# Channel mixer of a hybrid encoder block: weight tiles of 256x1024 and of whole 128-row strips, groups taken in pairs

## Chip, cores and metric

The kernel runs on all 8 cores of one Trainium2 chip. The time is the device time in microseconds (us) of the slowest core; the cores exchange nothing, and each reads every weight itself. Lower is better.

## The reference

One encoder block for 512 tokens of width 2048. The attention half (adaLN modulation, forgetting attention and gated DeltaNet heads, output projection) is untouched by the change; the second half, the channel mixer, is what matters here:

```python
def conv_ffn(h, w_up, conv_w, conv_b, w_down):
    u = jnp.einsum("btd,df->btf", h, w_up)
    u = causal_dwconv(u, conv_w, conv_b)
    gate, val = jnp.split(u, 2, axis=-1)
    return jnp.einsum("btf,fd->btd", jax.nn.silu(gate) * val, w_down)
...
        h = modulate(rms_norm(x, norm_ffn_pre[l]), sh_f, sc_f)
        y = conv_ffn(h, w_up[l], ffn_conv_w[l], ffn_conv_b[l], w_down[l])
        x = x + ga_f[:, None, :] * rms_norm(y, norm_ffn_post[l])
```

w_up is 2048x11264 (5632 gate columns, then 5632 value columns), w_down is 5632x2048, the depthwise convolution has 3 taps, and everything is float32.

## The kernel before

**Division.** In the channel mixer a core owns 64 tokens and carries 2 more in front of them for the convolution (NT = 66). It therefore needs all of w_up and w_down: 88 tiles of w_up and 44 of w_down, each 1 MB (128 partitions x 2048 float32), 132 in all.

**Groups.** The 5632 hidden columns are NG = 11 groups j of 512. `ffn_order` (L349) lists the tiles: gate j (4 tiles), value j (4), then down j-1 (4), so the down-projection is one group behind. `w_of` (L325 to L345) says what a tile holds. A w_up tile is 512 rows x 512 columns and a w_down tile is 512 rows x 512 columns; either way a partition receives 4 runs of 512 floats, 2 KB each.

**Transfers.** The sync engine (SP) issues the tiles in order (L417) into a ring of 11 slots, 8 in `raw_ffn` and 3 in `raw`. From the twelfth tile on it first waits until the split of the tile 11 places earlier is done, both halves (L410, `lo_done`).

**The split.** The matmuls work on pairs of float32r numbers. Each tile is two parts of 128x1024. ScalarE (ACT) rounds a part into `w_hi` (L924, `hi`); VectorE (DVE) subtracts that from the raw part into `w_lo` (L1351, `lo`); for one part in eight (`on_pool`, L314: the second half of the tile with q = 1 of each kind) GpSimd (POOL) does the subtraction (L1339). `w_hi` and `w_lo` have room for N_PART = 4 parts, so `hi` of a part waits until TensorE (PE) has used the part 4 places earlier (semaphore `w_used`).

**Matmuls.** For gate and value PE runs `token_unit` (L464 to L477): per part two blocks of 128 rows, three matmuls each (hi by hi, lo by hi, hi by lo), so six per part, into one of the two PSUM banks `acc`. A finished bank is copied by ACT to `u_tok` (`evac_u`, L1208), transposed by PE (`turn_u`) to features on partitions, in bank G[4] for gate and `nb` for value, and convolved by DVE from there (`ffn_conv`, L1828): 12 instructions in a row, 4 blocks of 128x64 for each of 3 taps (L1839, L1841). ACT takes SiLU of the gate, DVE multiplies (`hidden`, L1852), ACT and DVE split the product (`hid_hi`, `hidden_lo`). `down` (L884) adds into the four banks G[0] to G[3]: per part two blocks, two matmuls each (L894, L895), with the split halves of 64 tokens side by side on 128 rows; bank q is complete after tile q of the last group.

**Order.** All engines run in program order, and what stands between two parts of the split is written by hand in the loops over `wn`: on ACT `evac_u` after part 3 of value (of the gate) and part 2 of down (of the value), on DVE the gate's convolution at part 3 of down and the value's at part 4 of the next gate, `hidden` at part 7 of gate, `hidden_lo` at part 3 of value. PE transposes the gate ahead of down and the value in the middle of it.

**The end.** ACT copies G[0] to G[3] (L1246), PE folds the token halves (L910), then come squares, the norm (two table loads), the gated residual and the store.

## Time and profile before

| | |
|---|---|
| median of 3 runs | 1407.75 us (1405.63 to 1458.26) |
| the profiled execution's own time | 1411.72 us |
| its span, slowest core (core 1) | 1409.9 us |
| spans of the 8 cores | 1389.8 to 1409.9 us |
| mean granted TensorE clock of the cores | 0.942 to 0.950 |
| busy on core 1: PE, DVE, ACT, POOL | 1189.3, 1016.3, 695.7, 226.3 us |
| moved by DMA | 326.86 MB, of which HBM read 325.31 MB |
| rounding on ACT (L924) of w_up and w_down tiles in raw_ffn | 192 parts, 1057 ns each |
| subtraction on DVE (L1351) from raw_ffn | 170 parts, 1301 ns each |

The span is from the first to the last instruction of one core; the execution's own time is 1.8 us more. Busy time is that of instructions, which on PE overlap, so that its share doesn't say how near PE is to its peak.

### The profile page before, as it was taken

The page shows a single profiled execution, that of the slowest core. Times are in us where ns is not written, and L with a number is a line of the kernel's source. Part 1 is how long each engine was busy: PE and PEld are TensorE (multiplying, and loading weights), DVE is VectorE, ACT ScalarE, POOL GpSimd, SP SyncE. Part 2 cuts the span into 40 slices and gives each one's busy share as a digit, 9 for nine tenths or more (in the row PEclk, how much of TensorE's full clock was granted, in tenths as well). Part 3 has the DMA queues.
Part 4 walks back from the last instruction along what each step waited for, and adds up shares of the span by engine and source line. Part 5 has one row for each costly group of instructions (what it writes and reads, how often), then busy time and mean ns, then how long its engine had stood idle before and what let it go on. Part 6 is the DMA issues. An engine that isn't in the chain of part 4 may idle for free. (4 is left out here: it accounts for less than half of the span.)

```text
span 1409.9 us, 15179 instructions; the slowest of 8 cores (1389.8 to 1409.9 us)
## 1 busy us (share of the span) xinstructions
PE 1189.3 (84%) x5630; PEld 843.2 (60%) x5630; DVE 1016.3 (72%) x1481; ACT 695.7 (49%) x882; POOL 226.3 (16%) x154
## 2 busy tenths in 40 slices
PE   0788698699898998898888899896899999887885
PEld 0233386477687887787777687654455555454453
DVE  0257757868766667756776778586799998878777
ACT  4231446554452433523222324575677777766665
POOL 2012400000033222213321100000022222211210
PEclk9888899899999999998999999997999999999998
DMA  9988678868833253355564886689999999999994
GB/s 239 294 257 266 203 241 274 231 184 257 228 110 98 88 157 90 97 163 181 156 210 120 237 267 214 208 267 313 317 316 315 319 307 319 316 319 308 323 313 152
DMA packets 210697, 326.86 MB, mean 232 GB/s; under 512 B 5586, under 2 KB 71298, under 8 KB 210046
## 3 DMA queue, kind: packets, MB, share of 16 engines
q1 hardware_dynamic: 208000, 316.06, 72.4%
q0 software_dynamic: 2016, 5.60, 2.3%
q10 hardware_dynamic: 608, 4.23, 0.9%
q8 instruction: 45, 0.74, 0.2%
q14 instruction: 28, 0.23, 0.1%
HBM read 325.31 MB, written 0.56 MB: 231 GB/s over the span
## 5 line engine op out<-in xcount | busy, mean ns | idle before, releaser
L1351 DVE TENSOR_TENSOR w_lo<-raw,w_hi 128x1024 fp32r<-128x1024 f32 x208 | 254.2, 1251 | 63.5 <-ACT w_hi L924 62.1
L924 ACT ACTIVATE w_hi<-raw 128x1024 fp32r<-128x1024 f32 x216 | 221.4, 1053 | 146.8 <-DMA raw<-w_in 88.0
L1351 DVE TENSOR_TENSOR w_lo<-raw_ffn,w_hi 128x1024 fp32r<-128x1024 f32 x170 | 214.8, 1301 | 46.8 <-ACT w_hi L924 46.5
L924 ACT ACTIVATE w_hi<-raw_ffn 128x1024 fp32r<-128x1024 f32 x192 | 199.2, 1057 | 95.6 <-PE acc L474 45.3
L1385 DVE SCALAR_TENSOR_TENSOR ada_acc<-raw,cond,ada_acc 128x512 f32<-128x512 f32 x275 | 221.4, 805 | 20.2 <-DMA raw<-w_ada 11.3
L449 PE MATMUL acc<-x_hi,w_hi 128*128 128x512 f32 x512 | 213.0, 416 | 2.1 <-ACT kv L1050 2.1
L451 PE MATMUL acc<-x_lo,w_hi 128*128 128x512 f32 x512 | 210.0, 410 | 0.0
L453 PE MATMUL acc<-x_hi,w_lo 128*128 128x512 f32 x512 | 208.9, 408 | 0.0
L470 PE MATMUL acc<-w_hi,h_hi 128*66 128x512 f32 x352 | 143.7, 408 | 33.0 <-DVE w_lo L1351 28.0
L472 PE MATMUL acc<-w_lo,h_hi 128*66 128x512 f32 x352 | 142.4, 405 | 0.0
L474 PE MATMUL acc<-w_hi,h_lo 128*66 128x512 f32 x352 | 142.1, 404 | 0.0
L1311 POOL TENSOR_TENSOR work<-work,cst 128x512 f32<-128x512 f32 x48 | 69.6, 1457 | 272.9 <-DVE work L1611 155.8
L449 PEld LDWEIGHTS acc<-x_hi,w_hi 128*128 128x128 f32 x512 | 99.0, 193 | 21.2 <-ACT kv L1050 2.3
L451 PEld LDWEIGHTS acc<-x_lo,w_hi 128*128 128x128 f32 x512 | 99.6, 195 | 19.1 <-issue 2.2
L453 PEld LDWEIGHTS acc<-x_hi,w_lo 128*128 128x128 f32 x512 | 99.2, 194 | 17.8 <-issue 0.2
L470 PEld LDWEIGHTS acc<-w_hi,h_hi 128*66 128x66 f32 x352 | 49.7, 141 | 82.9 <-DVE w_lo L1351 32.2
L894 PE MATMUL G<-w_hi,hid 128*128 128x512 f32 x176 | 78.2, 444 | 19.8 <-POOL w_lo L1339 13.4
L1339 POOL TENSOR_TENSOR w_lo<-raw_ffn,w_hi 128x1024 fp32r<-128x1024 f32 x22 | 57.8, 2627 | 225.4 <-ACT w_hi L924 225.4
L481 PE MATMUL G<-work 128*128 128x128 f32 x496 | 71.2, 290 | 22.9 <-issue 17.6
L481 PEld LDWEIGHTS G<-work 128*128 128x128 f32 x496 | 64.9, 203 | 29.5 <-issue 27.8
L1639 DVE TENSOR_TENSOR work<-work,G 128x256 f32<-128x256 f32 x40 | 16.8, 421 | 80.2 <-PE G L690 79.7
L519 PE MATMUL G<-raw,cond 128*1 128x512 f32 x80 | 46.2, 731 | 30.9 <-DMA raw<-w_ada 30.1
(290 smaller groups left out, 1756.5 us busy)
## 6 DMA issues: line engine op xcount, KB each, us to landing
raw<-w_ada SPq DMA_DIRECT2D x84, 1024.0 KB, 6.8
raw_ffn<-w_up SPq DMA_DIRECT2D x67, 1024.0 KB, 17.3
raw<-w_in SPq DMA_DIRECT2D x56, 1024.0 KB, 7.0
raw_ffn<-w_down SPq DMA_DIRECT2D x29, 1024.0 KB, 17.1
raw<-w_up SPq DMA_DIRECT2D x21, 1024.0 KB, 17.5
raw<-w_out SPq DMA_DIRECT2D x16, 1024.0 KB, 7.1
raw<-w_down SPq DMA_DIRECT2D x15, 1024.0 KB, 16.8
raw_early<-w_ada SPq DMA_DIRECT2D x12, 1024.0 KB, 17.5
```

The lines of the kernel that those rows point to most:

```text
L449: mm(acc[u % 2][:, :], hi[:, c], xs(x_hi, k), start=k == 0, stop=False)
L451: mm(acc[u % 2][:, :], hi[:, c], xs(x_lo, k), start=False, stop=False)
L453: last = mm(acc[u % 2][:, :], lo[:, c], xs(x_hi, k), start=False, stop=k == KB - 1)
L470: mm(dst, hi_of(k), hi, start=k == 0, stop=False)
L472: mm(dst, hi_of(k), lo, start=False, stop=False)
L474: last = mm(dst, lo_of(k), hi, start=False, stop=k == KB - 1)
L481: last = mm(out_[:, h * P:(h + 1) * P], lhs(h), rhs(h), start=True, stop=True)
L894: mm(G[q][:, :], lhs, part_at(w_hi, part)[:, c], start=j == 0 and kk == 0, stop=False)
L924: A(part_at(w_hi, part), src_of(part), ACT.Copy).then_inc(S["hi_ready"], 1)
L1311: TT(heads(Upb[l % 2]), heads(Up_t), over_heads(cs(C_MU + P * (l + 1))), ALU.mult).then_inc(S["upb_ready"], 1)
L1351: TT(part_at(w_lo, part), src_of(part), part_at(w_hi, part).bitcast(F32), ALU.subtract)\
L1385: ins = STT(total, src, cond[:, k:k + 1], total, ALU.mult, ALU.add)
```

## The change

**Pairs.** The 11 groups become NB = 6 blocks (`FBLK`): group 0 alone, then five pairs. A block has 4 or 8 tiles of each kind, and the down-projection is one block behind.

**Tiles.** In a pair a w_up tile is 256 rows x 1024 columns (a partition receives 2 runs of 4 KB), and every w_down tile is 128 whole rows (one run of 8 KB). The first block's eight w_up tiles keep their form. The number of tiles, parts and bytes is the same, and so are the ring of 11 slots and that of 4 parts. In the order of issue 16 tiles of w_up now alternate with 8 of w_down, instead of 8 with 4.

**Banks.** A part of a w_up tile is one block of 128 rows by 1024 columns: its six matmuls go to two banks, acc0 and acc1 for gate, `nb` and G4 for value. The transposes write back into the same banks, and the convolution reads them there; so `up` waits at its start until the convolution of the block before has read them (`conv_g_ready`, `conv_v_ready`). In `down` a part is half a row strip: its four matmuls go to G0 and G1, or to G2 and G3, and all four banks are complete only with the last strip. PE around the gate's transposes, in a group before (they stand between value and down; u_tok0 is the copy of gate, hid the hidden values that down multiplies by):

```order
L470 MATMUL acc1<-w_hi,h2_hi 66x512
L472 MATMUL acc1<-w_lo,h2_hi 66x512
L474 MATMUL acc1<-w_hi,h2_lo 66x512
L432 MATMUL G4<-cst,u_tok0 128x66 x4
L894 MATMUL G0<-w_hi,hid1 128x512
L895 MATMUL G0<-w_lo,hid1 128x512
```

and now, within value (gm_row holds the copy):

```order
L903 MATMUL G4<-w_hi,h2_hi 66x512
L904 MATMUL G4<-w_lo,h2_hi 66x512
L905 MATMUL G4<-w_hi,h2_lo 66x512
L444 MATMUL acc0<-cst,gm_row 128x66 x4
L444 MATMUL acc1<-cst,gm_row 128x66 x4
L903 MATMUL nb<-w_hi,h2_hi 66x512
```

The gate's transposes moved from between value and down to after part 4 of value, the value's from the middle of down to after its part 4 of 16; `u_tok` now lies in `gm_row`.

**Convolution.** `ffn_conv` is a generator. A pair has 24 instructions for gate and 24 for value, of the same kind and size as before, and they are issued 2 at a time (3 or 4 in places) after a `lo`: the gate's in parts 8 to 15 of value and 0 to 3 of down, the value's in parts 8 to 15 of down and 0 to 3 of the next gate. The wait between taps is on the semaphore `fconv_step`. `hidden` and `hidden_lo` work on 128x512, at parts 8 and 12 of gate. DVE in a group before (conv0 is the gate's, conv1 the value's):

```order
L1351 TENSOR_TENSOR w_lo<-raw,w_hi 128x1024 x5
L1839 TENSOR_SCALAR conv0<-G4,vec 128x64 x4
L1841 SCALAR_TENSOR_TENSOR conv0<-G4,vec,conv0 128x64 x8
L1351 TENSOR_TENSOR w_lo<-raw_ffn,w_hi 128x1024 x8
L1839 TENSOR_SCALAR conv1<-nb,vec 128x64 x4
L1841 SCALAR_TENSOR_TENSOR conv1<-nb,vec,conv1 128x64 x8
```

and now, in the second half of down and into the next gate:

```order
L1385 TENSOR_TENSOR w_lo<-raw,w_hi 128x1024
L1882 TENSOR_SCALAR conv1<-G4,vec 128x64 x2
L1385 TENSOR_TENSOR w_lo<-raw,w_hi 128x1024
L1882 TENSOR_SCALAR conv1<-G4,vec 128x64 x2
L1385 TENSOR_TENSOR w_lo<-raw,w_hi 128x1024
L1884 SCALAR_TENSOR_TENSOR conv1<-G4,vec,conv1 128x64 x2
L1385 TENSOR_TENSOR w_lo<-raw,w_hi 128x1024
L1884 SCALAR_TENSOR_TENSOR conv1<-G4,vec,conv1 128x64 x2
L1385 TENSOR_TENSOR w_lo<-raw_ffn,w_hi 128x1024
L1884 SCALAR_TENSOR_TENSOR conv1<-G4,vec,conv1 128x64 x4
```

Twelve instructions that stood together are now spread over some six parts. The rest of the diff, cut to its core:

```diff
+FBLK = [(0, 1)] + [(j, 2) for j in range(1, NG, 2)]
+NB = len(FBLK)
...
-        u_tok = [sb(f"u_tok{b}", 512, F32, ffm) for b in range(2)]
-        conv_t = [sb(f"conv{b}", GRP * OWN, F32, ffm) for b in range(2)]
-        hid = [sb(f"hid{b}", GRP * 2 * OWN, F32R, ffm) for b in range(2)]
-        hid_f = sb("hid_f", GRP * OWN, F32, ffm)
+        conv_t = [sb(f"conv{b}", 2 * GRP * OWN, F32, ffm) for b in range(2)]
+        hid = [sb(f"hid{b}", 2 * GRP * 2 * OWN, F32R, ffm) for b in range(2)]
+        hid_f = sb("hid_f", 2 * GRP * OWN, F32, ffm)
         y2 = sb("y2", D, F32, ffm)
         diag = y2
+        u_tok = [gm_row[:, 0:1024], gm_row[:, 1024:2048]]
...
-            return 2 * W_FFN + 16 <= part < 2 * N_W - 8 and part % 2 == 1 and ffn_load(part // 2)[2] == 1
+            return 2 * W_FFN + 16 <= part < 2 * N_W - 8 and part % 2 == 1 and ffn_load(part // 2)[2] % 4 == 1
...
-            kind, j, q = ffn_load(wn)
+            kind, p, q = ffn_load(wn)
+            j, n = FBLK[p]
             if kind == "down":
-                return w_down[j * 512:(j + 1) * 512, q * 512:(q + 1) * 512], 4
+                return w_down[j * 512 + q * P:j * 512 + (q + 1) * P, :], 1
             col = j * 512 + (FF if kind == "val" else 0)
-            return w_up[q * 512:(q + 1) * 512, col:col + 512], 4
+            rows = 512 // n
+            return w_up[q * rows:(q + 1) * rows, col:col + n * 512], rows // P
...
+        for p in range(NB + 1):
+            if p < NB:
+                ffn_order += [(kind, p, q) for kind in ("gate", "val") for q in range(4 * FBLK[p][1])]
+            if p:
+                ffn_order += [("down", p - 1, q) for q in range(4 * FBLK[p - 1][1])]
...
+        def up_bank(b, val):
+
+            return ((nb, G[4]) if val else (acc[0], acc[1]))[b]
...
-            for j in range(NG):
-                up("gate", j)
-                up("val", j)
-                turn_u(j, 0)
-                if j:
-                    down(j - 1, j)
-                else:
-                    turn_u(0, 1)
-            down(NG - 1)
+            def turn_u(p, val):
+
+                for b in range(FBLK[p][1]):
+                    pe.wait_ge(S["u_evac"], up_count(p, val) + b + 1)
+                    turn(up_bank(b, val), u_tok[val][:, b * 512:(b + 1) * 512], NT, NT).then_inc(S["u_turned"], 1)
+
+            def up(p, val):
+
+                n = FBLK[p][1]
+                if p:
+                    pe.wait_ge(S["conv_v_ready" if val else "conv_g_ready"], p)
+                for at in range(8 * n):
+                    part = 2 * ffn_first["val" if val else "gate", p] + at
+                    if val and at == (5 if p else 3):
+                        turn_u(p, 0)
+                    if at == 5 and p == 1 and not val:
+                        turn_u(0, 1)
+                    if not val and p == 0 and at % 2 == 0:
+                        pe.wait_ge(S["h2_ready"], at // 2 + 1)
+                    pe.wait_ge(*lo_done(part))
+                    for i in range(2):
+                        k, b = (at, i) if n == 2 else (2 * at + i, 0)
+                        dst = up_bank(b, val)[0:NT, :]
+                        hi, lo = (t[:, i * 512:(i + 1) * 512] for t in (part_at(w_hi, part), part_at(w_lo, part)))
+                        mm(dst, xt(h2_hi, k), hi, start=k == 0, stop=False)
+                        mm(dst, xt(h2_hi, k), lo, start=False, stop=False)
+                        last = mm(dst, xt(h2_lo, k), hi, start=False, stop=k == KB - 1)
+                    last.then_inc(S["w_used"], 1)
+
+            def down(p):
+
+                pe.wait_ge(S["hid_ready"], p + 1)
+                n = FBLK[p][1]
+                for at in range(8 * n):
+                    if at == 5 and p + 1 < NB:
+                        turn_u(p + 1, 1)
+                    part = 2 * ffn_first["down", p] + at
+                    kk, half = at // 2, at % 2
+                    lhs = hid[p % 2][:, kk * 2 * OWN:(kk + 1) * 2 * OWN]
+                    pe.wait_ge(*lo_done(part))
+                    for q in (2 * half, 2 * half + 1):
+                        c = slice((q % 2) * 512, (q % 2 + 1) * 512)
+                        mm(G[q][:, :], lhs, part_at(w_hi, part)[:, c], start=p == 0 and kk == 0, stop=False)
+                        last = mm(G[q][:, :], lhs, part_at(w_lo, part)[:, c], start=False,
+                                  stop=p == NB - 1 and kk == 4 * n - 1)
+                    last.then_inc(S["w_used"], 1)
+
+            for p in range(NB):
+                up(p, 0)
+                up(p, 1)
+                if p:
+                    down(p - 1)
+            down(NB - 1)
...
+                    if kind == "val" and p == 0:
+                        if at == 2:
+                            evac_u(0, 0, 0)
+                    elif at in (3, 4):
+                        if kind == "val":
+                            evac_u(p, 0, at - 3)
+                        elif kind == "down" and p + 1 < NB:
+                            evac_u(p + 1, 1, at - 3)
+                        elif kind == "gate" and p == 1:
+                            evac_u(0, 1, at - 3)
+                    if kind == "gate" and p == 1:
+                        if at == 9:
+                            silu_g(0)
+                        if at == 15:
+                            hid_hi(0)
+                    if kind == "gate" and p >= 2 and at == 10:
+                        hid_hi(p - 1)
+                    if kind == "down" and p + 1 < NB and at == 7:
+                        silu_g(p + 1)
+                    if kind == "down" and p == NB - 2 and at == 14:
+                        hid_hi(NB - 1)
...
-                act.wait_ge(S["w_used"], 2 * (ffn_first["down", NG - 1] + q + 1))
+                act.wait_ge(S["w_used"], 2 * N_W - 1 + q // 2)
...
+            def ffn_conv(p, val):
+
+                nonlocal fconv_rounds
+                j0, n = FBLK[p]
+                dst = conv_t[val]
+                if p:
+                    v.wait_ge(S["hid_f_ready"], p)
+                for half in range(n):
+                    bank = up_bank(half, val)
+                    v.wait_ge(S["u_turned"], up_count(p, val) + half + 1)
+                    for r in range(FCONV):
+                        if r:
+                            v.wait_ge(S["fconv_step"], fconv_rounds)
+                        for b in range(GRP):
+                            col = V_FCONV + FB * val + GRP * (j0 + half) + b
+                            wt = [vec[:, col + P * i:col + P * i + 1] for i in range(4)]
+                            d = dst[:, (half * GRP + b) * OWN:(half * GRP + b + 1) * OWN]
+                            s_ = bank[:, b * NT + HALO - r:b * NT + NT - r]
+                            if r == 0:
+                                ins = TS(d, s_, wt[2], wt[3], ALU.mult, ALU.add)
+                            else:
+                                ins = STT(d, s_, wt[2 - r], d, ALU.mult, ALU.add)
+                            if b < GRP - 1:
+                                pass
+                            elif r < FCONV - 1:
+                                ins.then_inc(S["fconv_step"], 1)
+                                fconv_rounds += 1
+                            elif half == n - 1:
+                                ins.then_inc(S["conv_v_ready" if val else "conv_g_ready"], 1)
+                            yield
...
+            g_conv, v_conv = [[ffn_conv(p, val) for p in range(NB)] for val in range(2)]
...
-                    if kind == "down" and at == 3 and j + 1 < NG:
-                        ffn_conv(j + 1, 0)
-                    if kind == "gate" and j >= 1:
-                        if at == 4:
-                            if j == 1:
-                                ffn_conv(0, 0)
-                            ffn_conv(j - 1, 1)
-                        elif at == 7:
-                            hidden(j - 1)
-                    if kind == "val" and j >= 1 and at == 3:
-                        hidden_lo(j - 1)
-                    if kind == "down" and j == NG - 2 and at == 5:
-                        ffn_conv(NG - 1, 1)
-                        hidden(NG - 1)
-                    if kind == "down" and j == NG - 2 and at == 7:
-                        hidden_lo(NG - 1)
...
+                    if kind == "val" and p == 0 and at == 7:
+                        run(g_conv[0], 4)
+                    if kind == "gate" and p == 1:
+                        if at < 2:
+                            run(g_conv[0], 4)
+                        elif 8 <= at < 14:
+                            run(v_conv[0], 2)
+                        elif at == 14:
+                            hidden(0)
+                    elif kind == "gate" and p == 2:
+                        if at < 8:
+                            run(v_conv[1], 3)
+                    elif kind == "gate" and p > 2 and at < 4:
+                        run(v_conv[p - 1], 2)
+                    if kind == "gate" and p >= 2:
+                        if at == 8:
+                            hidden(p - 1)
+                        elif at == 12:
+                            hidden_lo(p - 1)
+                    if kind == "val" and p == 1 and at == 1:
+                        hidden_lo(0)
+                    if kind == "val" and p and at >= 8:
+                        run(g_conv[p], 2)
+                    if kind == "down" and p + 1 < NB:
+                        if at < 4:
+                            run(g_conv[p + 1], 2)
+                        elif p + 1 == NB - 1 and 7 <= at < 13:
+                            run(v_conv[p + 1], 4)
+                        elif p and p + 1 < NB - 1 and at >= 8:
+                            run(v_conv[p + 1], 2)
+                    if kind == "down" and p == NB - 2:
+                        if at == 13:
+                            hidden(NB - 1)
+                        elif at == 15:
+                            hidden_lo(NB - 1)
```

## Rows read from the trace of the kernel before

**Rows 1.** Windows of core 1 (us busy and count of each engine, granted clock, DMA share, GB/s).

```profile
950.00:1000.00 50.00, 37.73 (x171) 25.76 (x170) 36.41 (x56) 32.53 (x45) 0.00 (x0) 0.80 1.00 314
...
1051.00:1183.60 132.60, 119.36 (x504) 71.89 (x505) 122.90 (x175) 98.27 (x104) 29.84 (x11) 0.97 1.00 314
1183.60:1392.60 209.00, 174.56 (x712) 103.79 (x710) 170.65 (x257) 138.12 (x150) 38.30 (x15) 0.97 0.98 312
```

**Rows 2.** Windows of core 1, rounding on ACT alone (L924).

```profile
981.20:1051.00 69.80, 46.13 (x45) 0.94 1.00 316
1051.00:1183.60 132.60, 91.84 (x89) 0.97 1.00 314
```

**Rows 3.** Waits, 985 to 1183 us (total, times, longest).

```profile
ACT w_hi L924 <- PE acc L474: 43.3, 70, 4.6
```

**Rows 4.** Waits, 1190 to 1383 us.

```profile
ACT w_hi L924 <- DMA raw_ffn<-w_up: 23.7, 19, 1.7
```

**Rows 5.** ACT in order of time, first tiles of the mixer.

```profile
954.32 2.01 ACT L924 ACTIVATE w_hi<-raw_ffn 128x1024 fp32r<-128x1024 f32 x2 [1.53 <-DMA raw_ffn<-w_up]
...
981.19 1.06 ACT L924 ACTIVATE w_hi<-raw_ffn 128x1024 fp32r<-128x1024 f32 x1 [0.79 <-PE acc L474]
```

**Rows 6.** ACT in order of time, one group.

```profile
1147.10 4.33 ACT L924 ACTIVATE w_hi<-raw_ffn 128x1024 fp32r<-128x1024 f32 x4 [0.17 <-PE G L895]
...
1157.82 1.06 ACT L924 ACTIVATE w_hi<-raw_ffn 128x1024 fp32r<-128x1024 f32 x1 [0.32 <-PE acc L474]
1161.78 1.06 ACT L924 ACTIVATE w_hi<-raw_ffn 128x1024 fp32r<-128x1024 f32 x1 [2.91 <-PE acc L474]
...
1171.34 1.06 ACT L924 ACTIVATE w_hi<-raw 128x1024 fp32r<-128x1024 f32 x1 [0.32 <-PE acc L474]
1172.75 1.06 ACT L924 ACTIVATE w_hi<-raw 128x1024 fp32r<-128x1024 f32 x1 [0.35 <-PE acc L474]
...
1183.57 3.18 ACT L924 ACTIVATE w_hi<-raw_ffn 128x1024 fp32r<-128x1024 f32 x3 [0.17 <-PE G L895]
```

**Rows 7.** DVE in order of time, the same group.

```profile
1146.66 5.76 DVE L1351 TENSOR_TENSOR w_lo<-raw_ffn,w_hi 128x1024 fp32r<-128x1024 f32 x5
1153.05 2.72 DVE L1351 TENSOR_TENSOR w_lo<-raw_ffn,w_hi 128x1024 fp32r<-128x1024 f32 x1 [0.64 <-ACT w_hi L924]
1155.69 1.09 DVE L1839 TENSOR_SCALAR conv<-nb,vec 128x64 f32<-128x64 f32 x4
1156.82 1.75 DVE L1841 SCALAR_TENSOR_TENSOR conv<-nb,vec,conv 128x64 f32<-128x64 f32 x8
```

**Rows 8.** PE in order of time, around the stall of the same group.

```profile
1159.75 0.44 PE L470 MATMUL acc<-w_hi,h_hi 128*66 128x512 f32 x1 [2.03 <-DVE w_lo L1351]
...
1160.27 0.39 PE L474 MATMUL acc<-w_hi,h_lo 128*66 128x512 f32 x1
1160.50 0.40 PE L470 MATMUL acc<-w_hi,h_hi 128*66 128x512 f32 x1
...
1162.33 0.63 PE L474 MATMUL acc<-w_hi,h_lo 128*66 128x512 f32 x1
1162.76 0.63 PE L470 MATMUL acc<-w_hi,h_hi 128*66 128x512 f32 x1
```

**Rows 9.** Subtraction on DVE alone (L1351), windows of core 1.

```profile
1051.00:1183.00 132.00, 100.74 (x78) 0.97 1.00 314
```

**Rows 10.** DMA queues, 1190 to 1383 us (packets, MB, share of 16 engines).

```profile
q1 hardware_dynamic: 30615, 60.80, 100.0%
```

**Rows 11.** DMA queues, 10 to 20 us; q10 carries the 8 KB rows of x.

```profile
q10 hardware_dynamic: 316, 2.32, 69.0%
q0 software_dynamic: 318, 0.44, 16.4%
```

**Rows 12.** ACT in order of time, the end.

```profile
1390.56 2.96 ACT L924 ACTIVATE w_hi<-raw 128x1024 fp32r<-128x1024 f32 x3 [0.50 <-PE G L895]
...
1396.43 0.60 ACT L1246 ACTIVATE y<-G 128x512 f32<-128x512 f32 x1 [1.46 <-PE G L895]
```

More of the change, by code:

```diff
@@ L251, in build @@
             wo_evac r1_ready x1_ready x1_ss x1_sum xs_ready h2_t h2_f h2_hi_done h2_ready
-            u_evac u_turned conv_g_ready conv_v_ready silu_ready hid_f_ready hid_hi_ready hid_ready
+            u_evac u_turned fconv_step conv_g_ready conv_v_ready silu_ready hid_f_ready hid_hi_ready hid_ready
             y2_evac fold_done y2_ss y2_sum r3_ready fin_ready out_stored
@@ L865, in _ @@
                     last.then_inc(S["h2_t"], 1)
-            def up(kind, j):
-                u = U_FFN + 2 * j + (kind == "val")
-                stream = token_unit(u, ffn_first[kind, j], lambda k: xt(h2_hi, k), lambda k: xt(h2_lo, k), NT)
-                for k4 in range(4):
-                    if u == U_FFN:
-                        pe.wait_ge(S["h2_ready"], k4 + 1)
-                    run(stream, 12)
-            def turn_u(j, val):
-                pe.wait_ge(S["u_evac"], 2 * j + val + 1)
-                if j:
-                    pe.wait_ge(S["conv_v_ready" if val else "conv_g_ready"], j)
-                turn(nb if val else G[4], u_tok[val], NT, NT).then_inc(S["u_turned"], 1)
@@ L882, in down @@
-            def down(j, between=None):
-                pe.wait_ge(S["hid_ready"], j + 1)
-                for q in range(4):
-                    if q == 2 and between is not None:
-                        turn_u(between, 1)
-                    for kk in range(4):
-                        part = 2 * (ffn_first["down", j] + q) + kk // 2
-                        if kk % 2 == 0:
-                            pe.wait_ge(*lo_done(part))
-                        c = slice((kk % 2) * 512, (kk % 2 + 1) * 512)
-                        lhs = hid[j % 2][:, kk * 2 * OWN:(kk + 1) * 2 * OWN]
-                        mm(G[q][:, :], lhs, part_at(w_hi, part)[:, c], start=j == 0 and kk == 0, stop=False)
-                        last = mm(G[q][:, :], lhs, part_at(w_lo, part)[:, c], start=False, stop=j == NG - 1 and kk == 3)
-                        if kk % 2:
-                            last.then_inc(S["w_used"], 1)
@@ L1847, in hidden @@
[L1847 to L1858 removed]
+            fconv_rounds = 0
@@ new lines, in hidden, with hidden_lo @@
+            def hidden(p):
+                v.wait_ge(S["silu_ready"], p + 1)
+                v.wait_ge(S["conv_v_ready"], p + 1)
+                if p:
+                    v.wait_ge(S["hid_ready"], p)
+                c = slice(0, FBLK[p][1] * GRP * OWN)
+                TT(hid_f[:, c], conv_t[0][:, c], conv_t[1][:, c], ALU.mult).then_inc(S["hid_f_ready"], 1)
+            def hidden_lo(p):
+                v.wait_ge(S["hid_hi_ready"], p + 1)
+                n = FBLK[p][1]
+                h4 = hid[p % 2][:, 0:n * GRP * 2 * OWN].rearrange("p (k two t) -> p k two t", k=n * GRP, two=2)
+                TT(h4[:, :, 1, :], hid_f[:, 0:n * GRP * OWN].rearrange("p (k t) -> p k t", k=n * GRP),
+                   h4[:, :, 0, :].bitcast(F32), ALU.subtract).then_inc(S["hid_ready"], 1)
```

102 lines of the change are left out of this document (28 added, 74 removed).

## The prediction

> **What bounds the kernel now.** I read the windows of the slowest core first. From 950 us on the DMA engines are busy all the time (share 1.00, 314 to 316 GB/s) while PE, DVE and ACT all leave gaps [rows 1, 10], so one would call the whole channel mixer bound by DMA. The waits say that this holds for only half of it. Up to 1183 us ACT, which begins the work on every part, waits for PE to give a place in the ring of four parts back, 43.3 us in 70 waits [rows 3]; from 1190 us on it waits for tiles to land [rows 4]. The reader is to see two runners: the transfers start at 944 us, the first tile is rounded at 954.3, but the third only at 981.2, because its place in `w_hi` is released by PE, which first had to finish the output projection and the norm between the halves [rows 5]. The engines then run behind a stock of landed tiles and use it up.
>
> Their own pace: 45 roundings begin or end from 981.2 to 1051.0 us, 44 of them whole, so 22 tiles, and tile 24 (counted from 0) begins at 1051.0. In the next 132.6 us 88 whole parts follow, 44 tiles, 3.01 us each [rows 2]. The pace of the DMA: 60.80 MB in 193 us is 315 GB/s, 3.33 us for a tile of 1.049 MB [rows 10]. From the first landing at 954.3 the last of 132 tiles lands at 954.3 + 131 x 3.33 = 1390.5 us, and the last three roundings in fact begin at 1390.6 [rows 12]. So two limits lie close together: the DMA at 1390, and the engines, had they never waited for it, at 1051.0 + 107 x 3.01 = 1373. A change that only speeds up the DMA is worth 17 to 18 us at most, one that only speeds up the engines nothing. This one touches both.
>
> **The change part by part, first the DMA.** The bytes are the same; the runs grow from 2 KB to 4 KB (80 w_up tiles) and 8 KB (44 w_down tiles). The only long runs in this trace that come through a hardware queue are the 8 KB rows of x: in the stretch from 10 to 20 us their queue moved 2.32 MB with 69.0% of the engines' time, which is 2.32 MB in 6.9 us, 336 GB/s [rows 11], 3.12 us a tile. With 315 GB/s for 2 KB, one engine spends 104 ns on a run of 2 KB and 390 ns on one of 8 KB; a line through these is about 8.6 ns a run and the rest by bytes, so 4 KB takes some 199 ns, 329 GB/s, 3.19 us a tile. That is an estimate. The other end: the POOL queue in the same stretch, with small and mixed runs, got 0.44 MB out of 16.4%, 268 GB/s, 3.91 us a tile [rows 11]; I take the value next to the hardware queue's row and keep this one for the range. Landing of the last tile: 954.3 + 7 x 3.33 + 80 x 3.19 + 44 x 3.12 = 1370.1 us, 20.4 earlier than 1390.5.
>
> The Trainium skill (DMA: Bandwidth & Descriptors, Specifications) puts the smallest transfer at line rate at 512 B. By that rule 2 KB runs are already at line rate and nothing is gained here: the last tile would still land at 1390. The row on q10 speaks for a gain of 7%, but it is a short stretch with three queues mixed, so the rule is one of the rivals.
>
> **The engines.** One group before (12 tiles): gate takes 10.7 us on ACT (1147.10 to 1157.82), value 14.9 (to 1172.75), down 10.8 (to 1183.57), together 36.5 [rows 6]. What each engine needs: PE issues six matmuls 0.23 us apart for a part [rows 8], and ACT's starts are 1.41 us apart where nothing else interferes [rows 6]. DVE needs 1.15 us for a part (five in 5.76) and 2.84 for a convolution of twelve (1.09 + 1.75), 0.24 each [rows 7]. Value takes 14.9 instead of 8 x 1.41 = 11.3 because the twelve instructions stand together: PE runs dry for 2.03 us and afterwards issues its matmuls 0.43 us apart instead of 0.23 for some eight of them, the lower of the clock's two levels (1.2 GHz instead of 2.4) after the pause [rows 8]. That clump is what the weaving removes.
>
> A POOL subtraction beside a DVE one makes the latter 2.72 us instead of 1.2, so costs 1.5 at most [rows 7]; over the whole stretch 78 subtractions took 1.29 us each, 0.08 over 1.21, or 6 us for 11 of POOL, 0.6 each [rows 1, 9]. Before, one in three stood under the gate's convolution; now all stand beside subtractions and small pieces of convolution. I keep 0.6 to 1.5 for each, two per section.
>
> A pair now has three sections of 16 parts, and in each the slower engine sets the pace:
> gate: PE 16 x 1.41 = 22.6; DVE 14 x 1.15 + 8 x 0.24 + `hidden` and `hidden_lo` at half a subtraction each 1.2 + POOL 1.2 to 3.0 = 20.4 to 22.2. So 22.6.
> value: PE 22.6 and eight transposes, at most 8 x 0.23 = 1.8, taken as 1.0; DVE 16.1 + 16 x 0.24 + 1.2 to 3.0 = 21.1 to 22.9. So 23.6.
> down: DVE 16.1 + 24 x 0.24 + 1.2 to 3.0 = 23.1 to 24.9; PE 16 x 4 x 0.23 = 14.7 and the transposes.
> Together 69.3 to 71.1 us for 24 tiles, 2.89 to 2.96; with a little unevenness left I take 2.95 instead of 3.01. The engines would then begin the last tile at 1051.0 + 107 x 2.95 = 1366.7 us, 3.4 ahead of the DMA. So the DMA still sets the end, by little, and in the last ten tiles both do.
>
> **Waits and moved steps.** PE now waits for `conv_g_ready` and `conv_v_ready` ahead of each gate and value; behind it stand all matmuls of the block, and ACT and DVE behind those. The gate's convolution ends at part 3 of down, 12 parts (some 17 us) before the next gate: nothing. Only block 1 is tight: the gate's convolution of block 0 ends in DVE's order after two parts of gate 1, 2 x 1.15 + 8 x 0.24 = 4.2 us of DVE work after the last part of value 0, so 0 to 4.2 us once; the stock of landed tiles covers it, as the DMA is then 20 us ahead. On ACT the copies moved by one part, and two now stand where one stood, for twice the parts: the same work. SP's queue has the same 132 issues behind the same waits. I add 2 us for the two runners catching each other near the end.
>
> The tail: before, bank q of down was complete tile by tile and only the last of four copies (0.60 us) stood after PE's end [rows 12]. Now G2 and G3 are complete only with the last part, so two copies stand there: +0.6.
>
> Sum: -20.4 + 2.0 + 0.6 = -17.8 us on the profiled execution's 1411.7, giving 1393.9. That execution was 0.28% above the median of the runs, so on the median's scale 1393.9 x 1407.75 / 1411.72 = **1390**.
>
> **The rivals.**
> The engines stay slow: small convolution pieces between subtractions, each with its own wait and beside POOL, cost more than in a row, and the pace becomes 3.10. Then 1051.0 + 107 x 3.10 = 1382.7, the engines are the bound, 7.9 us before the 1390.6 of now, less 0.6 for the tail: 1400. For it: DVE was already busy 122.9 of 132.6 us [rows 1]. Against: in up sections PE is the slower one and hides them.
> Long runs are no faster: 1390.3 and the tail, 1408. For it: 2 KB is not short, and the whole chip may have its ceiling at these 315 GB/s. Against: q10's row.
> Both limits give way: the engines reach 2.89 and the DMA over 340 GB/s (124 tiles in 1360.2 - 977.6 us), so that it doesn't hold them. Then 1051.0 + 107 x 2.89 = 1360.2, 30 us less, and with the tail 1378. The Trainium skill (HBM Reference, Specifications (TRN2)) gives each core of a pair some 358 GB/s, which would allow it, 2.93 us a tile; no stretch of the mixer here shows more than 316.
> Slower than before: the granted clock. In the stretch from 950 to 1000 us it was 0.80, and 0.97 later [rows 1]. The new order keeps PE in up sections as the bound for 46.2 of 70 us, so what the clock loses is lost at once: at 0.80 these take 56.0 us, a pair 80.4, a tile 3.35; the last tile begins at 1409.5, 18.9 us later than now, and the time is 1427. It costs time against before once the clock is under some 0.86 in the mixer. For it: each pause drops the level [rows 8], and at each POOL part in down PE may pause. Against: the largest pause, the one behind the clump, goes.
>
> **How the numbers follow.** The forecast (1384 to 1396) 0.47; engines slow 0.20; no faster runs 0.11; both give way 0.13; clock or a slow form of the long runs (268 GB/s would put the last tile at 954.3 + 23.3 + 124 x 3.91 = 1462, 72 us later) 0.09. 2% is 28 us, about what a measurement of this kernel can tell from no change: faster than 1379.6 needs nearly all of "both give way", 0.14; slower than 1435.9 needs a clock under 0.78 or a slow DMA, 0.07; the rest, 0.79, is within. The range goes from 1375 to 1412.
>
> **What would show it.** The stretch from 1190 us: about 329 GB/s in w_up and 336 in w_down, where 315 stood; 315 again would make the DMA term wrong, 350 too. ACT's waits for DMA should be small until about 1340. The pause of 2 us on PE in each group and the matmuls 0.43 apart behind it should be gone, and from tile 24 on a tile should take 2.9 to 3.0 us; over 3.1 makes the sections wrong. The clock should stay near 0.97, and the last rounding should begin near 1372.

## The result, and the profile after

Median of four runs each: 1396.97 us (1389.03 to 1403.83) after, 1408.53 us before. The ratio is 0.9886, with a 95% interval from 0.9848 to 0.9923; the prediction's was 1390 / 1407.75 = 0.9874. So a gain of 0.8 to 1.5%, inside 2%. The ratio leaves out the one execution of before that fell in a slower state (1458.26 us). It is not the quotient of the medians: without that execution this is 1396.97 / 1407.75 = 0.9923, a gain of 10.8 us and the upper end of the interval. The size of the gain is thus less sure in whole times than in the stretch read below.

The slowest core of the profiled execution, and the group of DVE that the change touches most (busy and mean ns, then idle before it):

```profile
span 1402.0 us, 15103 instructions; the slowest of 8 cores (1370.8 to 1402.0 us)
...
L1385 DVE TENSOR_TENSOR w_lo<-raw_ffn,w_hi 128x1024 fp32r<-128x1024 f32 x170 | 239.4, 1431 | 22.5 <-ACT w_hi L948 21.4
```

One core's span is a poor measure here: it holds everything ahead of the mixer, and that varies more than the gain. The first eight tiles are issued at these times, on the slowest core after and on the slowest before (SP in order of time):

```profile
952.97 19.56 SPq L429 DMA_DIRECT2D raw_ffn<-w_up  x8
```

```profile
943.98 19.90 SPq L417 DMA_DIRECT2D raw_ffn<-w_up  x8
```

From there to the core's last instruction is what I call the mixer's stretch: 1402.0 - 953.0 = 449.0 us after, 1409.9 - 944.0 = 465.9 before. Over all eight cores it is 444.9 to 449.1 (median 446.6) after and 462.9 to 466.9 (463.9) before: 17.3 us less, and the two don't overlap (one profiled execution each), while its start lies anywhere from 926 to 953 us. All experiments below are read by this stretch, worked out in the same way from their traces, with the median of eight cores.

Windows of core 5 after (us, then busy and count of PE, PE's loads, DVE, ACT, POOL, then clock, DMA share, GB/s):

```profile
1056.60:1200.00 143.40, 128.60 (x538) 77.67 (x536) 135.98 (x190) 104.47 (x108) 29.88 (x12) 0.96 1.00 333
1200.00:1354.00 154.00, 138.57 (x580) 86.59 (x580) 145.65 (x203) 111.77 (x115) 30.21 (x12) 0.96 1.00 334
```

The DMA engines are still always busy, but move 333 to 334 GB/s where 314 and 312 stood [rows 1]. PE and DVE are both busier: 0.90 and 0.95 of the window, against 0.84 and 0.82 in the second one of before. The granted clock stayed. What ACT waits for has turned over. From 1190 to 1370 us (total, times, longest) its longest waits, and one of PE's, are:

```profile
ACT w_hi L948 <- PE G L922: 21.2, 19, 3.5
...
PE G L921 <- DVE w_lo L1385: 16.1, 14, 2.5
ACT w_hi L948 <- PE acc L905: 15.0, 30, 2.3
```

In the same stretch of before ACT waited 23.7 us for tiles to land [rows 4]; now no wait of ACT for a tile is among the leading ones. The tiles lie there and the engines are late. The DMA of core 5 from 1362 to 1382 us, in 40 slices of 0.5 us, and ACT at the end:

```profile
DMA  9999999999999998840000000000000000000000
```

```profile
1379.08 6.03 ACT L948 ACTIVATE w_hi<-raw 128x1024 fp32r<-128x1024 f32 x6
1387.40 2.22 ACT L1280 ACTIVATE y<-G 128x512 f32<-128x512 f32 x4 [2.28 <-PE G L922]
```

The last tile has landed by 1371.8 us, and its first part is rounded at 1382.9 (the fifth of the six roundings). Over the eight cores, medians from the stretch's start, the last tile landed at 444.8 and was taken (its rounding began) at 445.4 us before; now it lands at 422.5 and is taken at 427.5. So the transfers gained 22.3 us, 4.4 of them went to the engines' lateness, and the tail behind the last tile grew from 18.4 to 19.1: -22.3 + 4.4 + 0.7 = -17.2, against the 17.3 of the two medians.

### The profile page after: what moved, and what is told of

Read it like the earlier page. It is cut to its first block and busy times, and to the rows that moved or that the text cites. A ratio compares the mean times of both kernels' runs of the same rounds, so it can differ in the third digit from the quotient of the medians.

```text
span 1402.0 us, 15103 instructions; the slowest of 8 cores (1370.8 to 1402.0 us)
## 1 busy us (share of the span) xinstructions
PE 1199.1 (86%) x5630; PEld 855.3 (61%) x5630; DVE 1036.2 (74%) x1471; ACT 694.4 (50%) x872; POOL 220.7 (16%) x154
## 5 line engine op out<-in xcount | busy, mean ns | idle before, releaser
L1385 DVE TENSOR_TENSOR w_lo<-raw,w_hi 128x1024 fp32r<-128x1024 f32 x208 | 259.0, 1269 | 56.9 <-ACT w_hi L948 56.1
L1385 DVE TENSOR_TENSOR w_lo<-raw_ffn,w_hi 128x1024 fp32r<-128x1024 f32 x170 | 239.4, 1431 | 22.5 <-ACT w_hi L948 21.4
L463 PEld LDWEIGHTS acc<-x_lo,w_hi 128*128 128x128 f32 x512 | 100.1, 196 | 19.1 <-issue 2.2
L921 PE MATMUL G<-w_hi,hid 128*128 128x512 f32 x176 | 82.6, 469 | 26.2 <-DVE w_lo L1385 25.4
L493 PE MATMUL G<-work 128*128 128x128 f32 x496 | 71.8, 291 | 23.8 <-issue 18.6
L903 PE MATMUL acc<-w_hi,h_hi 128*66 128x512 f32 x176 | 71.3, 405 | 12.2 <-DVE w_lo L1385 9.4
L922 PE MATMUL G<-w_lo,hid 128*128 128x512 f32 x176 | 78.0, 443 | 0.0
L904 PE MATMUL acc<-w_lo,h_hi 128*66 128x512 f32 x176 | 70.2, 399 | 0.0
L905 PE MATMUL acc<-w_hi,h_lo 128*66 128x512 f32 x176 | 69.8, 396 | 0.0
## 6 DMA issues: line engine op xcount, KB each, us to landing
raw_ffn<-w_up SPq DMA_DIRECT2D x63, 1024.0 KB, 15.5
```

Source lines behind the costliest of these rows:

```text
L463: mm(acc[u % 2][:, :], hi[:, c], xs(x_lo, k), start=False, stop=False)
L493: last = mm(out_[:, h * P:(h + 1) * P], lhs(h), rhs(h), start=True, stop=True)
L903: mm(dst, xt(h2_hi, k), hi, start=k == 0, stop=False)
L904: mm(dst, xt(h2_hi, k), lo, start=False, stop=False)
L905: last = mm(dst, xt(h2_lo, k), hi, start=False, stop=k == KB - 1)
L921: mm(G[q][:, :], lhs, part_at(w_hi, part)[:, c], start=p == 0 and kk == 0, stop=False)
```

## The experiments

### What the gain comes from

Edit of e1 in the changed kernel; e5 has the w_up half of it alone, e6 the w_down half. The order of pairs, waits, weaving and POOL parts stay; a tile is again 512x512 with runs of 2 KB, and with it the order in which PE's matmuls go over the banks, which follows the tile's form, goes back (cut here):

```
-            rows = 512 // n
-            return w_up[q * rows:(q + 1) * rows, col:col + n * 512], rows // P
+            col += q // 4 * 512
+            return w_up[q % 4 * 512:(q % 4 + 1) * 512, col:col + 512], 4
...
-                return w_down[j * 512 + q * P:j * 512 + (q + 1) * P, :], 1
+                j += q // 4
+                return w_down[j * 512:(j + 1) * 512, q % 4 * 512:(q % 4 + 1) * 512], 4
```

> The changed kernel with its 124 long-run tiles cut as before (512 rows x 512 columns, 2 KB runs), in the new order of groups, banks and convolution. Mixer stretch here means: from the issue of the first w_up tile to the core's last instruction; it was 462.9 to 466.8 us on the eight cores before and 444.9 to 449.0 after. Theory (the gain is the DMA's, from the length of the runs): a tile takes 3.33 us again, 315 GB/s, ACT waits for DMA from about 1200 us on, mixer stretch 463 to 467 us, ratio to the kernel before 0.998 to 1.003. Rival (the gain comes from banks, pairs and weaving): DMA rate is beside the point, mixer stretch 447 to 452, ratio about 0.99.

> The changed kernel with only its w_up tiles cut into 2 KB runs (512 x 512), w_down still in 8 KB runs. Theory (time goes by the runs' length, tile by tile): w_up about 3.34 us a tile, w_down 3.07; 124 tiles cost 80 x 0.15 = 12 us more than in the changed kernel, where the DMA could have ended the mixer stretch at 440 to 442 us; so 452 to 456 us. Rival (only the whole mix or the order counts): as the changed kernel, 446, or as with all runs short, 459 to 462.

> The changed kernel with only its w_down tiles cut into 2 KB runs (512 x 512), w_up in 4 KB runs. Theory: w_down about 3.24 us a tile instead of 3.07, 44 x 0.17 = 7 us more of DMA: mixer stretch 447 to 450 us, as DMA and engines are then level. Rival (the 8 KB runs alone carry the gain): 456 to 462 us.

Windows 1190 to 1340 us, with the columns as above: first the changed kernel, then e1, e5, e6, each on its slowest core, but e1 on core 4, whose clock was as elsewhere.

```profile
1190.00:1340.00 150.00, 135.27 (x574) 82.73 (x572) 142.41 (x197) 110.55 (x114) 30.18 (x12) 0.98 1.00 334
```

```profile
1190.00:1340.00 150.00, 129.23 (x533) 71.93 (x532) 123.89 (x178) 99.32 (x104) 29.14 (x12) 1.00 1.01 317
```

```profile
1190.00:1340.00 150.00, 131.50 (x548) 78.17 (x546) 135.46 (x185) 103.11 (x108) 31.13 (x12) 0.98 1.00 323
```

```profile
1190.00:1340.00 150.00, 132.84 (x555) 80.14 (x556) 137.19 (x191) 104.84 (x110) 30.71 (x12) 0.98 1.00 327
```

| kernel | stretch, us | us a tile landed | w_up | w_down | ratio of the whole time |
|---|---|---|---|---|---|
| before | 463.9 | 3.32 | 3.38 | 3.24 | |
| changed | 446.6 | 3.14 | 3.19 | 3.07 | 0.9886 [0.9848, 0.9923] |
| e1, both short | 462.1 | 3.30 | 3.34 | 3.24 | 1.0005 [0.9973, 1.0037] |
| e5, w_up short | 453.0 | 3.24 | 3.33 | 3.08 | |
| e6, w_down short | 450.2 | 3.22 | 3.22 | 3.23 | |

In whole times short runs bring back all of the gain (1.0005), with the rest of the change in place. In the stretch it is 15.5 of the 17.3 us, but four cores of e1's profiled execution had a granted clock of 0.85 to 0.86; the four at 0.93 to 0.95 show 458.8 to 461.3, median 460.5, so 13.9 of the 17.3. The other 3.4 us stay open. On core 4 ACT waits for tiles again (1190 to 1360 us):

```profile
ACT w_hi L949 <- DMA raw_ffn<-w_up: 21.2, 17, 1.9
```

Either kind of tile gets faster by its own longer runs, whatever the other kind does: w_up by 0.14 us a tile in 4 KB runs, w_down by 0.16 in 8 KB runs. But 3.19 against 3.07 is not the price of 4 KB against 8: with 2 KB runs for both, w_down tiles land 0.10 to 0.14 us closer together than w_up tiles too. Windows that lie wholly within one kind, core 5 of the changed kernel, first w_up in 4 KB runs, then w_down in 8 KB runs, are within 2% of each other:

```profile
1221.00:1268.00 47.00, 45.22 (x201) 26.44 (x200) 43.20 (x55) 34.47 (x36) 10.17 (x4) 1.00 1.00 331
1272.00:1294.00 22.00, 18.48 (x73) 12.69 (x74) 22.00 (x39) 15.02 (x16) 3.77 (x2) 0.92 1.00 336
```

So most of the gain comes with the step from 2 to 4 KB. A tile's form in memory (how many rows it spans) changes together with its run length in every one of these runs, so the two are not told apart. e5 and e6 rest on one execution each, so there the stretch and the tile columns speak.

In e4 (the kernel before) and in e9 to e12 (the changed one) the DMA is taken out as a limit: from the twelfth tile on only the first half of each tile is loaded, and the engines work on all of it as ever, so the output is not the reference's:

```
+                if n >= N_RAW_FFN:
+                    dst, src = dst[:, 0:2, :], src[:, 0:2, :]
...
+                if n >= N_RAW_FFN:
+                    if blocks == 1:
+                        dst, src = dst[:, :, 0:1024], src[:, :, 0:1024]
+                    else:
+                        dst, src = dst[:, 0:blocks // 2, :], src[:, 0:blocks // 2, :]
```

> The kernel before, in which from the twelfth tile of the mixer on only the first two of four runs of each tile are loaded: half the bytes, so that the DMA is no limit (the other half of each slot keeps older data, so the output is not the reference's). Theory (engines' pace was never the problem and equals that of the changed kernel): 1051.0 + 107 x 3.0 = 1372, so the mixer stretch is 444 to 450 us, ratio 0.985 to 0.990, as with the changed kernel. Rival (the old order is the slower one once the DMA is out of the way): pace 3.1, mixer stretch 456 to 460, ratio 0.995.

The kernel before, at half the bytes, takes 445.5 us (ratio 0.9882, 0.9845 to 0.9918), with 3.00 us a tile from tile 24 to 124. That is the engines' own limit in the old order; the prediction had read 3.01. It is also, within 1 us, what the changed kernel takes.

### What sets the end now

> The changed kernel with half the bytes of each tile from the twelfth tile of the mixer on, so that the DMA is no limit (output not the reference's). Theory (its engines, not the DMA, set its end): tiles 24 to 124 at 3.05 to 3.08 us as in the changed kernel, mixer stretch 444 to 448 us. Rival (both limits interlock, the prediction's 2 us): 2 to 5 us less.

Half the bytes save the changed kernel nothing: 445.8 us against 446.6. So its engines set the end, and their limit in the new order is the one that the old order already had (445.5).

Three edits look at why. e8 and e3 let `on_pool` return False, in the kernel before and in the changed one; e2 puts the convolution back in clumps of twelve, at parts 3 and 11 of a section (counted from 0), which are the parts that POOL subtracts; e7 does both. The clump:

```
-                    elif kind == "gate" and p > 2 and at < 4:
-                        run(v_conv[p - 1], 2)
+                    elif kind == "gate" and p > 2 and at == 3:
+                        run(v_conv[p - 1], 12)
...
-                    if kind == "val" and p and at >= 8:
-                        run(g_conv[p], 2)
+                    if kind == "val" and p and at == 11:
+                        run(g_conv[p], 12)
```

> The changed kernel with its convolutions no longer woven: the same instructions in clumps of 12, four clumps to a pair, at the parts 3 and 11 that POOL subtracts. Theory (weaving is worth nothing, as a steady group took 2.98 us a tile before and 2.99 after): mixer stretch 443 to 450 us, ratio 0.986 to 0.990. Rival (the prediction's own term: a clump lets PE run dry for 2 us and costs 1.7 us): four clumps in each of five pairs, 34 us less what DVE gains, so a pace of 3.1 to 3.2 us a tile, mixer stretch 460 to 475, ratio 1.00 to 1.01.

> The changed kernel with all subtractions on DVE, none on POOL. Theory (in the trace of the changed kernel the DVE subtraction beside each POOL one takes 2.9 to 3.0 us instead of 1.2, so POOL takes 1.15 us off DVE and costs it 1.75): DVE saves 0.6 us for each of 30 POOL parts, and PE's pauses of 2.1 us in down go; pace 2.85 to 2.92 us a tile, then the DMA (3.12 us a tile) is the bound: mixer stretch 436 to 440 us, ratio 0.979 to 0.984. Rival (POOL relieves the busiest engine): DVE gains 30 x 1.15 us of work, mixer stretch 450 to 465, ratio 0.99 to 1.00.

> The changed kernel with both edits that helped the engines: convolutions in clumps of 12 and no subtraction on POOL. Theory (the DMA at 3.14 us a tile was already the bound in each of the two alone from about 1200 us on): mixer stretch 439 to 442 us, as without POOL alone; ratio 0.981 to 0.986. Rival (the engines still set the end, and the edits add up): 432 to 437 us.

> The kernel before with all subtractions on DVE. Theory (there the DMA at 3.33 us a tile sets the end, whatever the engines do): mixer stretch 461 to 465 us, ratio 0.997 to 1.002. Rival (POOL contention costs the kernel before as well): 450 to 456 us, ratio 0.98 to 0.99.

At full bytes: e2 444.2 us (0.9861 [0.9825, 0.9897]), e3 440.1 (0.9885 [0.9834, 0.9937]), e7 446.0 (0.9871 [0.9828, 0.9914]), e8 462.8 (0.9986 [0.9955, 1.0017]). POOL's parts are worth nothing to the kernel before, whose end the DMA sets. Taken out of the changed kernel they give 6.5 us back, and ACT waits for tiles again (e3, waits 1190 to 1360 us):

```profile
ACT w_hi L948 <- DMA raw_ffn<-w_up: 28.8, 25, 2.1
```

That was read as "POOL costs, so take it away everywhere", and e7 was to reach 439 to 442. It took 446.0, and its rival failed as well: without POOL the clumps are worse than the weaving (446.0 against 440.1), with POOL better (444.2 against 446.6). The two edits don't add up. At full bytes the DMA can cut such differences off, so the four kernels were taken at half the bytes.

> As the run with half the bytes, and no subtraction on POOL: the engines' own pace without POOL. Theory (a POOL part costs DVE 1.75 us and saves 1.15): 0.6 x 6 parts = 3.6 us per pair of DVE time, most of it in down, and the 2 us pauses of PE go: tiles 24 to 124 at 2.90 to 2.97 us, mixer stretch 428 to 436 us. Rival (DVE isn't the bound in most sections): above 3.0, stretch 440 or more.

> As before it, and the convolutions in clumps of 12: what weaving is worth when POOL is silent and the DMA no limit. Theory (weaving hides DVE's small instructions in sections where PE is the slower engine, a clump can't be hidden by a ring of four parts): the clumped form is slower, by 1 to 1.7 us per clump, tiles 24 to 124 at 3.1 us or more. Rival (weaving is worth nothing in itself): within 0.02 us a tile of the woven form.

> The changed kernel with half the bytes from the twelfth tile on and the convolutions in clumps of 12, POOL subtracting as in the changed kernel: the fourth corner, beside the changed kernel (445.8 us of mixer stretch with half the bytes), without POOL (427.8), clumped and without POOL (443.6). Theory (a clump of 12 lies at the part that POOL subtracts, and a convolution reads PSUM and is not slowed by POOL, so POOL's subtraction runs under it; in the woven form it runs beside a DVE subtraction and slows that): steady pairs at 68 to 69 us, mixer stretch 427 to 433 us. Rival (POOL costs 18 us and clumps 16 us, and the two add up): 455 to 462 us.

| stretch at half the bytes, us | with POOL parts | without |
|---|---|---|
| woven | 445.8 (e9) | 427.8 (e10) |
| in clumps | 423.6 (e12) | 443.6 (e11) |

ACT's roundings alone from 1060 to 1340 us (busy, count, clock, DMA share, GB/s), in the order e9, e10, e11, e12:

```profile
1060.00:1340.00 280.00, 193.56 (x185) 0.96 0.57 174
```

```profile
1060.00:1340.00 280.00, 204.81 (x195) 1.00 0.61 183
```

```profile
1060.00:1340.00 280.00, 193.90 (x186) 0.97 0.57 174
```

```profile
1060.00:1340.00 280.00, 207.32 (x198) 0.99 0.61 184
```

Two roundings are a tile, so 3.03, 2.87, 3.01 and 2.83 us a tile. The cross is large: POOL's parts cost 18.0 us beside woven convolution and save 20.0 beside clumps. e12 was expected between 427 and 433; the direction was right and the gain larger. A clump without POOL was expected to cost 1 to 1.7 us; 15.8 us over 20 clumps is 0.8. By section of a steady pair, from the starts of ACT's roundings, medians of eight cores:

| us | gate | value | down | pair |
|---|---|---|---|---|
| e9, woven, POOL | 23.9 | 22.7 | 25.0 | 71.6 |
| e10, woven, no POOL | 23.9 | 22.7 | 21.9 | 68.5 |
| e12, clumps, POOL | 22.3 | 22.7 | 21.2 | 66.2 |
| e11, clumps, no POOL | 23.4 | 23.8 | 24.5 | 71.6 |

In the woven order POOL's parts cost nothing in a steady gate or value section and 3.1 us in each down section; the down sections of the whole mixer hold 16.4 of the 18.0 us. What they cost there stands in the order of time. The changed kernel, core 5, around two POOL parts of a down section: DVE, then POOL, then PE.

```profile
1196.15 1.21 DVE L1385 TENSOR_TENSOR w_lo<-raw_ffn,w_hi 128x1024 fp32r<-128x1024 f32 x1
...
1197.67 3.00 DVE L1385 TENSOR_TENSOR w_lo<-raw_ffn,w_hi 128x1024 fp32r<-128x1024 f32 x1
1200.60 0.85 DVE L1884 SCALAR_TENSOR_TENSOR conv<-acc,vec,conv 128x64 f32<-128x64 f32 x4
...
1209.20 2.89 DVE L1385 TENSOR_TENSOR w_lo<-raw_ffn,w_hi 128x1024 fp32r<-128x1024 f32 x1
```

```profile
1197.20 2.40 POOL L1373 TENSOR_TENSOR w_lo<-raw_ffn,w_hi 128x1024 fp32r<-128x1024 f32 x1 [8.75 <-ACT w_hi L948]
1208.48 2.52 POOL L1373 TENSOR_TENSOR w_lo<-raw_ffn,w_hi 128x1024 fp32r<-128x1024 f32 x1 [8.88 <-ACT w_hi L948]
```

```profile
1200.73 0.50 PE L921 MATMUL G<-w_hi,hid 128*128 128x512 f32 x1 [2.12 <-DVE w_lo L1385]
...
1212.14 0.50 PE L921 MATMUL G<-w_hi,hid 128*128 128x512 f32 x1 [2.13 <-DVE w_lo L1385]
```

POOL ends at 1199.60 and 1211.00 us, and the subtraction that DVE began meanwhile ends at 1200.67 and 1212.09, 1.07 and 1.09 later: about the time that it needs alone (1.15). So DVE does not run slowly beside POOL, it stands until POOL is done. It is so at all 30 POOL parts of this core: the subtraction begun beside POOL's ended 1.08 to 1.09 us after it, and took 2.68 us in the mean (2.11 to 3.40), by when it began. A POOL part takes some 1.2 us of work from DVE and makes it stand for 1.5 in the mean. At the two shown it stands for 1.7 to 1.8, both parts come out late, and PE pauses for 2.1 us. e12, core 0, DVE and then POOL, with the convolution where POOL subtracts:

```profile
1185.97 1.09 DVE L1888 TENSOR_SCALAR conv<-nb,vec 128x64 f32<-128x64 f32 x4
1187.10 1.75 DVE L1890 SCALAR_TENSOR_TENSOR conv<-nb,vec,conv 128x64 f32<-128x64 f32 x8
1188.77 6.89 DVE L1391 TENSOR_TENSOR w_lo<-raw,w_hi 128x1024 fp32r<-128x1024 f32 x6
```

```profile
1185.13 3.16 POOL L1379 TENSOR_TENSOR w_lo<-raw_ffn,w_hi 128x1024 fp32r<-128x1024 f32 x1 [7.23 <-ACT w_hi L954]
```

From 1186.0 to 1188.3 both run, and the twelve pieces of convolution take 1.09 + 1.75 us, the same as on their own [rows 7]: they read `nb` in PSUM and, beside the columns of weights, at most one operand in SBUF; the subtraction reads two in SBUF. The Trainium skill (SBUF — State Buffer, SBUF: two separate sides) says it of the machine: DVE, in an operation with two inputs in SBUF, and GpSimd, reading SBUF, hold their shared pair of ports as an exclusive lock, and the later one is blocked for the whole operation. The trace agrees: POOL began first at both parts, and DVE ended 1.07 and 1.09 us after it. What a clump costs where POOL does not subtract beside it shows in e11, core 6, DVE and then PE:

```profile
1192.72 1.09 DVE L1888 TENSOR_SCALAR conv<-acc,vec 128x64 f32<-128x64 f32 x4
1193.85 1.76 DVE L1890 SCALAR_TENSOR_TENSOR conv<-acc,vec,conv 128x64 f32<-128x64 f32 x8
1195.53 3.48 DVE L1391 TENSOR_TENSOR w_lo<-raw_ffn,w_hi 128x1024 fp32r<-128x1024 f32 x3
```

```profile
1196.80 0.50 PE L927 MATMUL G<-w_hi,hid 128*128 128x512 f32 x1 [2.68 <-DVE w_lo L1391]
```

No part is finished while the twelve pieces run, and PE stands for 2.7 us; in e12 POOL finishes one meanwhile. In these readings the cause is seen at single instructions. That they make up all of the 18 and 20 us is inferred from the four kernels and their sections; the pauses were not added up one by one.

## Why the prediction came out as it did

The time holds in part by luck: the engines were not where the sum had them, and what they lost was nearly covered by what the transfers gained beyond their term.

**The DMA term** (-20.4 us) was right in kind and nearly in size: -22.3. It rested on a line through one short stretch of 8 KB rows, which gave 329 GB/s for 4 KB and 336 for 8 KB; the windows within one kind show 331 and 336. The rival "long runs are no faster", with the 512 B of the Trainium skill (DMA: Bandwidth & Descriptors, Specifications) as its rule, is refuted by e1: with eight cores streaming, 2 KB runs move 317 GB/s and the mix of 4 and 8 KB 334.

**The engines' pace** is the step that failed. The sum left tile 24 at its old time and put 2.95 us a tile behind it, and so the engines 3.4 us ahead of the DMA at the last tile. They were 5.0 behind, at 3.07 from tile 24 to 124. The steady pair was near: gate 23.9, value 22.7, down 25.0, together 71.6 or 2.98 a tile, where 69.3 to 71.1 was worked out. Most of the miss lies in the sections that don't follow the pattern, and these were put at the pattern's pace: on core 0 14.0 us for the four tiles of the first down, 25.6 for the gate behind it, 26.1 for the next down and 29.1 for the last woven down, together 8.4 above the steady ones. Another error helped: tile 24 began 102.3 us into the stretch, 3.7 earlier than before (106.0, medians of eight cores), where the sum had put nothing for it.

Within the pair, gate was worked out at PE's 22.6 and took 23.9, with POOL's parts or without (e10). Value was worked out at 23.6 and took 22.7. Down took 25.0, where 23.1 to 24.9 was worked out, and 21.9 without POOL. The price of a POOL part, 0.6 to 1.5 us of DVE's time, held at its upper end (1.5). What the section's count in busy times could not show is who waits: each of the two POOL parts of a down section also made PE pause for 2.1 us or more. e10 shows the size: without POOL the same order runs at 2.92.

**The removed clump** was overpriced. The group that was read takes 36.5 us, but in the trace of before the groups of the stretch it was taken from alternate between 36.4 and 35.2 (starts of ACT's roundings), so two of them take 71.6, the same as a pair now. The pause of 2.03 us on PE [rows 8] stands in each of them, while the granted clock went to its lower level behind it only in every second one. These are the value sections of two groups of before, core 1, the second with the drop:

```profile
1122.50:1136.10 13.60, 11.46 (x50) 6.61 (x50) 12.72 (x15) 9.28 (x10) 2.94 (x1) 1.00 1.00 320
1157.80:1172.70 14.90, 12.95 (x49) 7.48 (x50) 12.57 (x16) 9.28 (x10) 2.41 (x1) 0.89 1.01 328
```

PE paused for 2.05 us in the first as well (at 1124.6 us), so "each pause drops the level" is not what the trace shows. The pause behind the clump is gone, but e2 and e12 say that the clump had been covering the POOL part. The pause moved; it did not go.

**The interlock** was put at 2 us, the two runners meeting near the end; the engines' lateness was worth 4.4. The tail was put at +0.6 and measured +0.7. With the DMA's 22.3 for 20.4 the two errors nearly cancel: -17.8 forecast, -17.2 found in the stretch. In whole times the median lies 7 us above the 1390 and 1 us above the band of 1384 to 1396 that had the largest chance, inside the range.

**The granted clock** stayed (0.933 to 0.948 over the cores, 0.96 in the mixer), so the slower rival had nothing to stand on here. The rival "both give way" asked for engines at 2.89 us a tile; e12 has them at 2.84, but at full bytes (e2) the transfers hold it at 3.14.

**A better version** by the stretch is e3, the changed kernel without POOL parts, 6.5 us less than the changed one. In whole times the changed kernel, e2, e3 and e7 can't be told apart; their intervals overlap. e3's ratio was expected at 0.979 to 0.984 and came out at 0.9885. There the transfers are the bound again: e3's last tile lands at 422 us, as the changed kernel's does, and is taken at once. e2's engines are faster than e3's at half the bytes, but at full bytes it takes the last tile 3 us after e3 does. Up to tile 120 it follows the transfers as e3 does (both tiles begin 390 us into the stretch) and loses this in the last twelve tiles; why is not shown.

## What to carry to other kernels

Before a term is taken from a helper engine, look in the order of time at what the main engine does beside it: an offloaded subtraction was a gain under twelve pieces of convolution; beside another subtraction it gave nothing in gate and value and cost 3 us in each down section. Price the sections that break the pattern one by one. Where two limits lie within some 1% of the whole time, take one away (here: half the bytes) to read the other; busy shares don't give it. And with a start of the stage that wanders by 27 us between cores, measure the stretch that the change touches, on all cores.

## What was not expected of the hardware

Once the other core of its pair had finished, a core's transfers ran faster. The DMA view of core 5 after, from 1350 to 1372 us in slices of 0.55 us, and of core 4 from 1344 to 1364 in slices of 0.5:

```profile
GB/s 328 343 283 343 298 283 432 432 432 387 447 432 447 417 402 447 432 447 402 417 432 417 462 372 432 402 462 372 432 432 447 387 402 432 447 402 357 238 30 0
```

```profile
GB/s 410 328 328 360 311 377 328 295 344 328 328 360 262 295 311 197 279 147 33 33 0 0 0 0 0 0 0 0 0 0 0 0 0 0 0 16 0 0 0 33
```

Core 4 runs dry at 1352 to 1354 us, and core 5 steps from about 315 to about 430 at 1353.3. The kernel before does the same with short runs: core 1 from 1374 to 1392 us (slices of 0.45), where core 0's last tile lands at 1384.2:

```profile
GB/s 314 178 287 332 282 264 273 305 282 314 300 314 314 296 387 355 323 360 364 355 369 373 419 405 405 401 396 401 378 382 364 246 218 87 36 0 0 0 18 0
```

Core 7 steps up in the same way when core 6's last tile lands, at 1354.9. The ends of core 3 at 1348.7 and core 1 at 1350.7 leave no step in core 5. Each core's times count from its own first instruction, and nothing here says that the cores of a pair start together; that the ends and steps agree within about 1 us in three pairs is the reason to lay them side by side. So the 315 to 334 GB/s are what a core gets with its neighbour streaming, while 2 KB runs still cost some 7% both ways (about 400 against 430). The Trainium skill (HBM Reference, Specifications (TRN2)) has the two cores share their memory's bandwidth at some 358 GB/s each and a lone core well above it. The step agrees; while both streamed, no window of 130 us or more shown here came above 334. The prediction's "no stretch of the mixer here shows more than 316" overlooked this end of the trace of before. No run here was made to stop one core of a pair early, so the cause of the step is read from three such endings, not tested.
